# The query projection of a gated-delta block with its operands exchanged

## The diff under test

In `query_slot` the weights become the stationary operand, one 128 x 128 block for each head and k-tile, and 67 tokens of the input are streamed. The result has the head's dimension on the partitions, as `query_tap` wants it. ScalarE copies it into `q_raw`, the eight transposes and their semaphore go, and `query_tap` reads SBUF where it read PSUM. A slot has 16 matmuls of 67 columns where it had 4 of 512.

```diff
--- before.py
+++ after.py
@@ -175,6 +175,7 @@
         k_t2 = flat("att", 256, 384)
         q_s = flat("att", S, 640)
         z_tmp = lflat("z", D)
+        q_raw = lflat("z", D).rearrange("p (h n) -> p h n", h=NH)
         a_t = flat("k", 4 * S).rearrange("p (j c a n) -> p j c a n", j=4, c=4, a=2)
         pr = grid("arg", NH, P)
         pt = grid("arg", NH, P, D)
@@ -249,10 +250,10 @@
              "pl_ok", "z_mm", "z_ok", "u_mm", "u_ok", "wb_mm", "wb_ok", "z6_mm", "z6_ok", "u6_mm", "u6_ok", "ktr_mm",
              "tk_ok"])
 
-        (own_mm, acc_a, acc_v, qtr_mm, qtap, qconv_ok, q_ok, qsq_ok, qss_mm, kq_mm,
+        (own_mm, acc_a, acc_v, qtap, qconv_ok, q_ok, qsq_ok, qss_mm, kq_mm,
          at_ok, ks_mm, rt_ok, r_ok, vn_mm, vn_ok, su_mm, s_ok, o_mm, o_dve, oa_ok, oms_ok,
          ot_ok, of_ok, on_ok, y_ok, ytr_mm, yt_ok) = map(sem, [
-             "own_mm", "acc_a", "acc_v", "qtr_mm", "qtap", "qconv_ok", "q_ok", "qsq_ok", "qss_mm", "kq_mm",
+             "own_mm", "acc_a", "acc_v", "qtap", "qconv_ok", "q_ok", "qsq_ok", "qss_mm", "kq_mm",
              "at_ok", "ks_mm", "rt_ok", "r_ok", "vn_mm", "vn_ok", "su_mm", "s_ok",
              "o_mm", "o_dve", "oa_ok", "oms_ok", "ot_ok", "of_ok", "on_ok",
              "y_ok", "ytr_mm", "yt_ok"])
@@ -451,9 +452,9 @@
                 w = arrived(SLOTS["dq"] + i)
                 for kk in range(2):
                     k = 2 * i + kk
-                    for half in range(2):
-                        m = pe.matmul(ps[:, 6 + half, :], own[:, k, :], w[:, kk, 512 * half:512 * half + 512],
-                                      start=k == 0, stop=k == 7)
+                    for h in range(NH):
+                        m = pe.matmul(heads(6)[:, h, C - 3:P], w[:, kk, P * h:P * h + P], own[:, k, C - 3:P],
+                                      start=k == 0 and h % 4 == 0, stop=k == 7, skip_group_check=True)
                 m.then_inc(own_mm, 1)
 
             pe.wait_ge(init_ok, 1)
@@ -721,10 +722,6 @@
 
             pe.wait_ge(acc_a, ACCS.index("dq_b") + 1)
             new_values(0)
-            pe.wait_ge(tk_ok, 2)
-            for h in range(NH):
-                m = pe.transpose(heads(2)[:, h, :], zq[:, P * h:P * h + P], ident)
-            m.then_inc(qtr_mm, 1)
             pe.wait_ge(tk_ok, 3)
             folded("bra", folded_t(yt), 1, 0)
             state_update(0)
@@ -1074,7 +1071,8 @@
             u6_copy(3)
             act.wait_ge(own_mm, done("dq"))
             for half in range(2):
-                act.activation(zq[:, S * half:S * half + S], ps[:, 6 + half, :], ACT.Copy).then_inc(acc_a, 1)
+                act.activation(q_raw[:, 4 * half:4 * half + 4, C - 3:P], heads(6)[:, 4 * half:4 * half + 4, C - 3:P],
+                               ACT.Copy).then_inc(acc_a, 1)
 
             def new_value_copies(t):
                 for g_ in range(2):
@@ -1299,14 +1297,14 @@
             dve.wait_ge(earg_ok, NB + 1)
             dve.tensor_tensor(at, at, mat("mask_a", NH, C), ALU.add).then_inc(earg_ok, 1)
 
-            q_rows = heads(2)
+            q_rows = q_raw
             qw = conv_w[:, 0:NH, :]
             q_prod = q_tmp.rearrange("p (h n) -> p h n", h=NH)
 
             def query_tap(d):
 
                 if d == 0:
-                    dve.wait_ge(qtr_mm, 1)
+                    dve.wait_ge(acc_a, ACCS.index("dq_b") + 1)
                     dve.tensor_tensor(qT, q_rows[:, :, C:P], cols(qw[:, :, 3], NH, C), ALU.mult).then_inc(qtap, 1)
                     return
                 if d > 1:
```

## The program it belongs to

```python
z = h @ w_in                       # 1024 columns of z are the raw delta queries
dqkv = jax.nn.silu(causal_short_conv(dqkv, conv_w))     # 4 taps along the tokens
dq, dk, dv = _split_cols(dqkv, (DN_QK_W, DN_QK_W, DN_V_W))
dq = l2_normalize(dq.reshape(B, S, DN_HEADS, DN_KEY_DIM))   # 8 heads of 128
...
o = jnp.einsum('bhcd,bhde->bhce', qd, state) + jnp.einsum('bhcm,bhme->bhce', a, v_new)
```

## Baseline

| | before |
|---|---|
| median of 3 runs | 367.63 us (365.32 to 369.86) |
| the profiled execution | 369.11 us, span of its slowest core 367.3 us |
| spans of the 8 cores | 353.6 to 367.3 us |
| PE busy | 316.0 us, 86% of the span |
| DVE, ACT busy | 147.1 us, 133.6 us |
| chain that ended last, by engine | PE 61%, DMA 14%, DVE 13%, ACT 8% |
| weights `w_own` loaded per core | 65 slots of 1024 KB |

### Profiler output for the unedited kernel

The page is one execution under the profiler, slowest core; times in us unless marked ns, Lnnn a source line. Parts: engine busy times, 40 slices in busy tenths (PEclk is TensorE's granted clock), DMA queues, the critical chain, the costliest instruction groups (busy, mean ns, idle before and its releaser), DMA issues.

```text
span 367.3 us, 4660 instructions; the slowest of 8 cores (353.6 to 367.3 us)
## 1 busy us (share of the span) xinstructions
PE 316.0 (86%) x1898; PEld 189.2 (52%) x1898; DVE 147.1 (40%) x278; ACT 133.6 (36%) x259; POOL 60.9 (17%) x36
## 2 busy tenths in 40 slices
PE   2788797993999999999936999999959889999953
PEld 0137675682967866555616657677822223333210
DVE  2654415325056567988784001467650011000001
ACT  3823435897235575343453413414410001000001
POOL 1463222222022202222057200000100000000000
PEclk9899999999579999999985599999988999999998
DMA  7993999643022337657448226355999999999980
GB/s 170 308 348 130 239 253 290 223 172 138 35 89 95 161 114 288 252 215 286 162 121 273 96 86 259 130 214 191 314 319 327 355 336 338 352 342 345 329 342 31
DMA packets 14790, 83.27 MB, mean 227 GB/s; under 512 B 2576, under 2 KB 2864, under 8 KB 6448
## 3 DMA queue, kind: packets, MB, share of 16 engines
q1 hardware_dynamic: 12672, 79.96, 63.3%
q10 hardware_dynamic: 2096, 3.01, 3.3%
HBM read 82.69 MB, written 0.28 MB: 226 GB/s over the span
## 4 chain that ended last, share of the span: by engine, by line
PE 61%; DMA 14%; DVE 13%; ACT 8%; issue 2%; ACTq 1%; SPq 1%; DVEq 0%
PE ps L443 20%; PE ps L400 16%; DMA arena<-w_own 9%; PE ps L455 4%; DVE arena L1161 4%; DMA arena<-x_t 3%; ACT arena L850 3%; DMA scr_g<-arena 2%; PE ps L514 2%; PE ps L520 2%; PE ps L709 2%; PE ps L699 1%; ACT arena L835 1%; PE ps L529 1%; PE ps L638 1%
## 5 line engine op out<-in xcount | busy, mean ns | idle before, releaser
L443 PE MATMUL ps<-arena 128*64 128x512 f32 x376 | 88.4, 601 | 5.9 <-DMA arena<-w_own 5.0
L400 PE MATMUL ps<-h_hi,w_hi 128*128 128x512 f32 x128 | 53.5, 418 | 6.8 <-DVE arena L1161 4.8
L356 POOL TENSOR_TENSOR w_lo<-arena,w_hi 128x1024 fp32r<-128x1024 f32 x16 | 38.1, 2381 | 122.8 <-ACT w_hi L823 122.8
L443 PEld LDWEIGHTS ps<-arena 128*64 128x64 f32 x376 | 24.9, 137 | 53.3 <-issue 44.8
L400 PE MATMUL ps<-h_lo,w_hi 128*128 128x512 f32 x128 | 51.2, 400 | 0.0
L400 PE MATMUL ps<-h_hi,w_lo 128*128 128x512 f32 x128 | 51.2, 400 | 0.0
L1161 DVE SCALAR_TENSOR_TENSOR arena<-ps,arena 128x511 f32<-128x511 f32 (+2 forms) x48 | 35.9, 749 | 26.9 <-ACT arena L835 25.7
L400 PEld LDWEIGHTS ps<-h_hi,w_hi 128*128 128x128 f32 x128 | 24.6, 192 | 20.9 <-issue 12.8
L400 PEld LDWEIGHTS ps<-h_hi,w_lo 128*128 128x128 f32 x128 | 24.7, 193 | 5.6
L400 PEld LDWEIGHTS ps<-h_lo,w_hi 128*128 128x128 f32 x128 | 24.7, 193 | 4.8 <-issue 0.2
L835 ACT ACTIVATE arena<-ps,arena 128x512 f32<-128x512 f32 x16 | 10.9, 684 | 38.7 <-DVE ps L1150 38.6
(11 more groups left out here) (207 smaller groups left out, 408.3 us busy)
## 6 DMA issues: line engine op xcount, KB each, us to landing
arena<-w_own SPq DMA_DIRECT2D x56, 1024.0 KB, 11.1
late<-w_own SPq DMA_DIRECT2D x9, 1024.0 KB, 19.5
arena<-w_kv SPq DMA_DIRECT2D x16, 512.0 KB, 6.0
arena<-x_t SPq DMA_DIRECT2D x4, 512.0 KB, 9.4
arena<-scr_g ACTq DMA_DIRECT2D x4, 512.0 KB, 8.8
late<-row_params SPq DMA_DIRECT2D x1, 768.0 KB, 12.5
arena<-consts ACTq DMA_DIRECT2D x1, 424.0 KB, 9.4
arena<-x_own SPq DMA_DIRECT2D x1, 256.0 KB, 5.3
```

The costliest lines, as they stand in the source:

```text
L356: pool.tensor_tensor(w_lo[:, b % RK, :], raw[:, b % RK, :], w_hi[:, b % RK, :].bitcast(F32), ALU.subtract).then_inc(w_ok, 1)
L400: m = pe.matmul(out_ap, lhs[a], rhs[b], start=first and n == 0, stop=last and n == 2)
L443: m = pe.matmul(ps[64 * half:64 * half + 64, ACC_BANK[name], :], lhs(k), w[:, kk, 512 * half:512 * half + 512], start=k == 0, stop=k == to ...
```

## On the chip

Slower: a run takes 5.4% more time than it did.

| | before | changed |
|---|---|---|
| median of 4 runs | 366.77 us | 391.42 us (389.08 to 399.4) |
| the profiled execution | 369.11 us | 389.08 us |
| ratio | 1 | 1.0536, 95% interval 1.0376 to 1.0696 |
| span of the slowest core, profiled execution | 367.3 us | 387.3 us |
| spans of the 8 cores | 353.6 to 367.3 us | 371.9 to 387.3 us |

The change makes the kernel about 5% slower. The ratio is taken from executions in the fast state alone, for the changed kernel those of 389.08 us and of 384.62 us (a fifth one, which the median leaves out), while three of the four behind its median are slow ones, so the ratio lies under that of the medians (1.067).

What follows compares the result with a forecast made beforehand. TensorE was taken to bound the kernel from first query slot to scan. Slots plus 9.1 us, other work up to 13.1 more, less 0.87 for transposes and some 4 for clock return: about plus 17, so 385 us, range 369 to 392.

Steps and rivals of the forecast that it cites:

- The two terms that were too small: From first query slot to scan: four slots at half clock, plus 9.1 us; other work, up to 13.1 less some 4.
- TensorE bounds this stretch and passes its delay on: First query slot to scan: TensorE runs without a gap, weight loads wait 14.6 us, so its delay reaches the end.
- weight loading replaces streaming: In the query slots at full clock: weight loading takes streaming's place, so the gain is about 1 us, no more.
- The estimate, 3.4 us a slot: New query slot at full clock: some 3.4 us, from the L520 row, against 3.64 us now.
- the one for half clock: New query slot at half clock: 6.4 us, from the L520 row of 16 instructions in 3.20 us.
- the mis-sized term: The four query slots at half clock: 25.6 us instead of 16.5, plus 9.1.
- the new slots leave the clock at half until the scan: Query slots: without the 512-column matmuls, the clock was expected to stay at half until the scan's wider matmuls.
- the untouched work between the slots pays as well: Other work from 212.5 to 236.6 us: 13.1 us, costing up to 13.1 more at half clock.
- some 4 for a clock that comes back in the scan: Deducted from the loss: some 4 us, because the clock should come back before the last new values.
- the transposes give back 0.87 us: At the query slots: the removed transposes save 0.87 us.
- The other side: First query slot: busy narrow stream raises the clock as the wide one did, 366.5 us; within 2% was given 0.15.

## Looking back

### Why the prediction was right

The main cause is TensorE's clock. The narrow slots left it at half (1.2 GHz) from the first query slot to the scan, some 50 us in which the engine was never idle, where the wide ones had brought the full clock (2.4 GHz) within their first slot. The stretch from the first query slot to the first branch slot (the first work of the branch projections, early in the scan) took 51.10 us instead of 30.49. Streaming 128 columns instead of 67 through the same weight loads brought the clock back in the first slot and the time back to that of the kernel before (ratio 0.9978, 0.992 to 1.0037, against 1.0536 for the change).

The forecast was 385 us in a range of 369 to 392: the time before plus some 17 us (17.3 from the terms below). The chain lost 20.6. The two terms that were too small, by 2.5 and 0.8 us, make up the difference. The measured median, 391.42 us, lies only 0.6 us inside the range.

- That TensorE bounds this stretch and passes its delay on: right. It grew by 20.6 us on the slowest cores, and the span by 20.0 us.
- That weight loading replaces streaming, so that even full clock would give about 1 us and no more: right. With the clock restored by eight 512-column matmuls put ahead of them, the four narrow slots took 3.52 and three times 3.72 us, 14.68 us together; four wide slots at full clock would be 14.56 (4 x 3.64). The estimate, 3.4 us a slot from one-column matmuls behind weights of the same size, was a little low, and so was the one for half clock: 6.4 us a slot, where 7.02 were measured. That is the mis-sized term: plus 9.1 us was forecast for the slots, plus 11.6 measured (28.1 less 16.5).
- That the new slots leave the clock at half until the scan: right on seven of the eight cores of the profiled execution; on the eighth it came back one slot earlier and its span was 6.6 us under that of a core which had begun 0.45 us before it. The rows of the kernel before made this step likely and did not settle it: the small tiles just ahead of the first slot kept half clock over 4 us of busy TensorE, but the one-column matmuls ran at both levels (16 instructions in 3.20 us and in 1.68). That 67 columns would fall on the slow side, where 128 do not, was not worked out, and to that extent it was luck.
- That the untouched work between the slots pays as well, up to 13.1 us less some 4 for a clock that comes back in the scan, so 9.1: measured 9.9 us, from 13.1 (30.49 less 16.50 and less 0.87) to 23.0 (51.10 less 28.10).
- That the transposes give back 0.87 us: they are gone from the chain, and 11.6 + 9.9 - 0.87 = 20.6 us is what the stretch grew by. At restored clock the stretch was 0.3 us shorter than before (30.18 us with 128 columns), too little to show in the kernel's time.
- The other side, that a busy narrow stream raises the clock in the first slot and the kernel ends at 366.5 us, did not come at 67 columns, but is what happened at 128.

The Trainium skill, "TensorE: Matmul & The Clock Gate", Part 1, says that "the default state is throttled, and activity releases the throttle". The traces agree, with a limit that matters here: a busy PE in the profile is not by itself enough. In the changed kernel PE was busy all of 207.0 to 252.6 us at 0.50, and PEld (its weight loads) for 43.5 of those 45.6 us.

### What to carry to other kernels

Before narrowing a stream to drop unused columns, look at which matmuls brought the clock up: where the row of the granted clock rises during the very instructions that are to shrink, price the change at half clock for them and for everything behind them up to the next dense stretch. When weight loads already set the pace, columns are nearly free (at full clock 128 instead of 67 cost 0.05 us a slot here, 3.77 against 3.72), and unused ones can pay for themselves. The order of the operands was then nearly indifferent: the stretch took 30.18 us with 128 columns and no transposes, 30.49 us in the wide order with them.

### What the runs showed of the hardware that was not expected

Once at full clock the same narrow slots did not lose it: with eight 512-column matmuls put ahead of the first slot, the granted clock stayed at 1.00 for 31.7 us of narrow slots and small tiles. So the same instructions ran at either level, 3.72 or 7.02 us a slot, by what stood ahead of them.

In the changed kernel the full clock came back at the transposes of the keys or right behind them. On core 6 the rise fell into the eight transposes behind the third slot (0.54 over 233.91 to 235.59 us, 1.00 from there). On three more cores it fell into the sixteen behind the last slot (core 2: 0.69 over 248.66 to 251.27 us, 1.00 from there). On the other four it fell just behind those, in the first new values of the scan, which are matmuls of 128 columns (core 0: 0.50 over 252.56 to 255.97 us, 0.72 to 257.00). The Trainium skill, "TensorE: Matmul & The Clock Gate", Part 4, says that the full clock doesn't engage for transposes; on four cores here it came while transposes ran. That the transposes themselves brought it is not shown. Why core 6 got it one slot before the others is open; it was not tried.
